# Attention scores of a hybrid decoder block on 8 cores: keys stored unsplit and split on chip, queries kept on chip, scores as three 64-row products with both maps side by side

## Chip, cores and metric

One Trainium2 chip; the kernel runs on all 8 cores at once, each core computing 256 of the 2048 output rows on its own. The metric is the device time in microseconds of the slowest core.

## What is computed (reference, cut)

One layer: an RMS norm, one input projection that feeds three token mixers (a gated DeltaNet, a differential attention, a short gated convolution), branch projections merged by sigmoid gates, an output projection, a norm and the residual. All in float32. The change is in the differential attention: 4 heads, two 64-wide score maps per head, values 128 wide.

```python
q = (q * DIFF_QK_DIM ** -0.5).reshape(bsz, seq, DIFF_HEADS, 2, DIFF_QK_DIM)   # DIFF_QK_DIM = 64
k = k.reshape(bsz, seq, DIFF_HEADS, 2, DIFF_QK_DIM)
s = jnp.einsum('bqhmd,bkhmd->bhmqk', q_blk, k)
s = jnp.where(dist >= 0, s - slopes[:, None, None, None] * dist, NEG_INF)
p = jax.nn.softmax(s, axis=-1)
p = p[:, :, 0] - lam * p[:, :, 1]
o = jnp.einsum('bhqk,bkhe->bqhe', p, v)
```

## The kernel before

Every product of the projections is made in three parts with a fast 32-bit matrix type (F32R): each operand is split into a high part (the value rounded to F32R, a copy on ScalarE) and a low part (the rest, a subtraction on GpSimd or VectorE), and high x high, high x low and low x high are added in PSUM (mm3, lines 952 to 954).

The order of the work is written out by hand for each engine; the engines meet only through semaphores, and each runs its own list strictly in order. The stages are:

- Units (FULL): keys and values of the DeltaNet and of the attention are projected for all 2048 positions, 128 features at a time in four blocks of 512 positions. The attention keys ("K", 16 blocks) and values ("V", 16 blocks) come last; their 32 blocks are called beats. During a beat TensorE also makes the transposes and the Gram product of one chunk of the DeltaNet, for which SyncE loads kT and dec and stores ktok_all and low_all (load_gram, store_ktok, store_low). The load of dec for one chunk waits until the store of low_all of an earlier one has landed (line 635). For each K block ScalarE copies the high part and stores it, GpSimd makes the low part (line 874) and ScalarE stores that too (k_parts, lines 1416 and 1424).
- Chunks: the DeltaNet recurrence over 16 chunks, with "own" blocks between (the projections of the core's own 256 rows, own_block). Four own blocks ("qa") are the queries; they are split on VectorE and stored (q_parts, line 615). The gate blocks go through two buffers gate_st and are stored by SyncE (store_own, line 619); the store must have landed before the buffer is written again.
- Attention: 8 items (4 heads x 2 tiles of 128 rows). While TensorE makes the scores of item j+1, it also makes the transposes of the probabilities of item j (turn_probs, L1201), their product with the values of item j-1 (weigh, L1215), and one or two own blocks. VectorE adds the ALiBi table and takes the maxima (biased, L2068), through three PSUM banks; ScalarE takes the exponentials (exps); VectorE inverts the sums (invert); GpSimd scales the second map and, for items 0 to 5, the ALiBi table for the next head (second_map, L930 and L926); VectorE combines the maps (combine, L1712 on s_buf); only then can the transposes of the item start. Head h+2's keys are loaded by SyncE in item 2h+1, behind the own loads of that item, of which the last waits for the item's last own block.
- Merge: branch products with the gates, output projection, norm.

In memory k_in has the high part of the keys in partitions 0 to 63 and the low part in 64 to 127, so one score block of 512 keys is two 128-row products, of the query's high and of its low part:

```python
for part in range(2):
    last = pe.matmul(bank[n % SCORE_BANKS][:, 0:w],
                     q_in[:, h, m, part, t * P:(t + 1) * P].bitcast(F32R),
                     k_in[h % 2][:, m, g * R:g * R + w].bitcast(F32R),
                     start=(part == 0), stop=(part == 1))
```

## Time and profile before

| | |
|---|---|
| time, median of 3 runs (lowest to highest) | 906.22 us (905.81 to 910.97) |
| profiled execution: span of the slowest core (core 2) | 916.5 us |
| its other cores | 888.0 to 900.7 us |
| TensorE busy (core 2) | 840.5 us, 92% |
| VectorE, ScalarE, GpSimd busy | 510.9, 353.7, 386.7 us |
| moved by DMA | 145.72 MB, 159 GB/s |
| chain that ended last | PE 60%, DMA 19%, DVE 11% |

The profile page is one execution on its slowest core, and the span runs from the first to the last instruction; the page shows no other time of that execution. A busy TensorE is one that has matmuls in its pipeline, so 92% says where it stood still, not how near it is to its peak. All rows below are of core 2.

### The profile page before, as it was taken

The numbers are of one execution on the slowest core, as the hardware profiler recorded it, in microseconds if no ns is written. First come the engines' busy times: TensorE is split into PE (matmuls) and PEld (weight loads), VectorE is DVE, ScalarE is ACT, GpSimd is POOL, SyncE is SP. The second block draws the span as 40 slices with busy tenths as digits, with TensorE's granted clock in tenths as the row PEclk, the third lists the DMA queues.
The fourth block names the chain that finished last, engine by engine and source line by source line (L and its number), as shares of the span: only waits on it lengthen the run. The fifth ranks groups of instructions, "written<-read, shape, count | busy, mean of one in ns | idle before, by whom it ended". The sixth has DMA issues, their size and how long they took to land.

```text
span 916.5 us, 13716 instructions; the slowest of 8 cores (888.0 to 916.5 us)
## 1 busy us (share of the span) xinstructions
PE 840.5 (92%) x5193; PEld 730.7 (80%) x5193; DVE 510.9 (56%) x938; ACT 353.7 (39%) x671; POOL 386.7 (42%) x227
## 2 busy tenths in 40 slices
PE   3999999999987979989989999999996799999787
PEld 2765888888866857868979999989985699999776
DVE  6987538666211249769543354545515575563793
ACT  5762113111544545300322333324334456655742
POOL 3871111120432424111455666647645386634560
PEclk9999999999989989999989999989997799999999
DMA  7431112116698779451797767656688655817941
GB/s 209 138 115 69 69 69 69 69 70 115 143 179 194 203 203 260 109 168 58 192 259 177 188 183 217 179 138 171 215 192 247 186 134 172 224 42 218 314 152 47
DMA packets 113730, 145.72 MB, mean 159 GB/s; under 512 B 32192, under 2 KB 80512, under 8 KB 110208
## 3 DMA queue, kind: packets, MB, share of 16 engines
q1 hardware_dynamic: 104944, 121.73, 49.3%
q10 hardware_dynamic: 8720, 23.11, 8.8%
q8 instruction: 42, 0.69, 0.3%
q14 instruction: 24, 0.20, 0.1%
HBM read 108.08 MB, written 36.73 MB: 158 GB/s over the span
## 4 chain that ended last, share of the span: by engine, by line
PE 60%; DMA 19%; DVE 11%; SPq 4%; issue 2%; ACT 2%; POOL 1%; DVEq 0%; ACTq 0%
PE bank L952 14%; PE bank L954 13%; PE bank L953 13%; PE bank L958 8%; DMA low_all<-dec 7%; DMA gates<-gate_st 5%; DVE xT_lo L1712 4%; PE bank L1180 2%; DVE inv_prod L1709 2%; PE bank L1215 2%; PE bank L979 2%; DMA stage<-x_pieces 2%; PE bank L1201 2%; DVE s_buf L1712 1%; SPq L653 1%
## 5 line engine op out<-in xcount | busy, mean ns | idle before, releaser
L828 POOL TENSOR_TENSOR w_r<-w_slot,w_r 128x1024 fp32r<-128x1024 f32 (+1 forms) x69 | 179.8, 2606 | 250.0 <-ACT w_r L1311 247.2
L952 PE MATMUL bank<-xT_hi,w_r 128*128 128x512 f32 x512 | 208.6, 407 | 20.9 <-DVE xT_lo L1712 16.1
L953 PE MATMUL bank<-xT_lo,w_r 128*128 128x512 f32 x512 | 203.0, 397 | 0.0
L954 PE MATMUL bank<-xT_hi,w_r 128*128 128x512 f32 x512 | 202.9, 396 | 0.0
L952 PE MATMUL bank<-xo_hi,w_r 128*128 128x256 f32 (+1 forms) x448 | 133.6, 298 | 11.2 <-DVE gate_st L1709 9.3
L1311 ACT ACTIVATE w_r<-w_slot 128x1024 fp32r<-128x1024 f32 (+1 forms) x73 | 74.5, 1040 | 178.0 <-DMA w_slot<-w_full 95.6
L952 PEld LDWEIGHTS bank<-xT_hi,w_r 128*128 128x128 f32 x512 | 98.6, 193 | 47.5 <-DVE xT_lo L1712 12.0
L953 PE MATMUL bank<-xo_lo,w_r 128*128 128x256 f32 (+1 forms) x448 | 129.0, 288 | 0.0
L954 PE MATMUL bank<-xo_hi,w_r 128*128 128x256 f32 (+1 forms) x448 | 128.7, 287 | 0.0
L954 PEld LDWEIGHTS bank<-xT_hi,w_r 128*128 128x128 f32 x512 | 98.3, 192 | 21.2
L953 PEld LDWEIGHTS bank<-xT_lo,w_r 128*128 128x128 f32 x512 | 98.8, 193 | 20.2 <-issue 0.7
L952 PEld LDWEIGHTS bank<-xo_hi,w_r 128*128 128x128 f32 x448 | 87.5, 195 | 13.9 <-issue 10.3
L953 PEld LDWEIGHTS bank<-xo_lo,w_r 128*128 128x128 f32 x448 | 87.7, 196 | 0.6 <-issue 0.2
L954 PEld LDWEIGHTS bank<-xo_hi,w_r 128*128 128x128 f32 x448 | 87.6, 196 | 0.0
L1712 DVE SCALAR_TENSOR_TENSOR stage<-raw,vec,stage 128x2048 f32<-128x2048 f32 x24 | 64.5, 2688 | 0.9
L828 POOL TENSOR_TENSOR raw<-raw,stage 128x512 fp32r<-128x512 f32 x16 | 17.5, 1094 | 92.7 <-ACT stage L1311 92.7
L1709 DVE TENSOR_TENSOR inv_prod<-inv_Tt,inv_L 128x2 f32<-128x2 f32 (+45 forms) x122 | 46.4, 420 | 9.2 <-DMA inv_L<-low_all 9.1
L1709 DVE TENSOR_TENSOR state<-state_d,bank 128x512 f32<-128x512 f32 x15 | 10.3, 688 | 70.4 <-PE bank L958 70.3
L2068 DVE CUSTOM_DVE_ANT_0 s_buf<-bank,alibi 128x512 f32<-128x512 f32 x64 | 40.2, 669 | 16.7 <-PE bank L1180 16.4
L1712 DVE SCALAR_TENSOR_TENSOR xT_lo<-stage,vec,xT_hi 128x512 fp32r<-128x512 f32 x32 | 47.5, 1540 | 2.3 <-ACT xT_hi L1311 2.2
L828 POOL TENSOR_TENSOR pairM<-low,consts 128x512 f32<-128x512 f32 x16 | 20.8, 1302 | 65.9 <-DMA ktok<-ktok_all 65.9
L828 POOL TENSOR_TENSOR wb_lo<-wb_raw,wb_hi 128x512 fp32r<-128x512 f32 x24 | 36.9, 1570 | 21.8 <-ACT wb_hi L1311 21.8
(213 smaller groups left out, 1490.9 us busy)
## 6 DMA issues: line engine op xcount, KB each, us to landing
w_slot<-w_own SPq DMA_DIRECT2D x56, 512.0 KB, 4.7
kv_saved<-stage ACTq DMA_DIRECT2D x8, 1024.0 KB, 4.0
k_in<-k_parts SPq DMA_DIRECT2D x8, 1024.0 KB, 14.0
w_slot<-w_full SPq DMA_DIRECT2D x15, 512.0 KB, 4.6
stage<-x_pieces SPq DMA_DIRECT2D x6, 1024.0 KB, 5.9
wb_raw<-w_branch SPq DMA_DIRECT2D x24, 256.0 KB, 6.4
kT<-kv_saved SPq DMA_DIRECT2D x16, 256.0 KB, 5.8
dec<-cum_rows SPq DMA_DIRECT2D x16, 256.0 KB, 5.7
```

The lines of the kernel that those rows point to most:

```text
L828: return pool.tensor_tensor(out_, a, b, op)
L952: pe.matmul(dst, lhs[0], rhs[0], start=first, stop=False)
L953: pe.matmul(dst, lhs[0], rhs[1], start=False, stop=False)
L954: return pe.matmul(dst, lhs[1], rhs[0], start=False, stop=last)
L958: last = pe.matmul(dst[:, h * P:(h + 1) * P], lhs[:, h, :], rhs[:, h, :], start=True, stop=True)
L979: last = pe.matmul(dst[0:4 * H, :], w_ab[:, k, :], x[:, k, cols], start=start, stop=stop)
L1180: last = pe.matmul(bank[n % SCORE_BANKS][:, 0:w], q_in[:, h, m, part, t * P:(t + 1) * P].bitcast(F32R), k_in[h % 2][:, m, g * R:g * R + w] ...
L1201: last = pe.transpose(dst[:, k * P:(k + 1) * P], s_buf[j % 2][:, 0, at:at + P], ident)
L1311: return act.activation(out_, in_, func, **kw)
L1709: return dve.tensor_tensor(out_, a, b, op)
L1712: return dve.scalar_tensor_tensor(out_, a, s, b, op0, op1)
L2068: dve.tensor_tensor_reduce(s_buf[p][:, m, g * R:g * R + w], bank[n % SCORE_BANKS][:, 0:w], alibi[:, t, g * R:g * R + w], 1.0, -3e38, ALU.a ...
```

## The change

Keys: the K blocks are evacuated and stored once, unsplit (k_saved, 256 KB a block); the copy on ScalarE and the subtraction on GpSimd in the beats go away. For each head one load of 1 MB brings k_raw; ScalarE makes k_hi, and k_lo is made in place of k_raw, by VectorE in four parts for head 0 (after the last chunk) and by GpSimd in two parts for heads 1 to 3 (at the start of item 2h-2, ahead of that item's second_map).

Queries: q_hl stays on chip; the four stores of 256 KB and the two loads of 1 MB go away.

Scores: per group of 512 keys six 64-row products, three for each map, the maps alternating in partitions 0 to 63 and 64 to 127 and in two banks. The order of the work follows: TensorE takes one group (both maps) at a time, VectorE has group 0 of item j+1 ahead of combine(j) and groups 1 to 3 behind it, ScalarE takes both exponentials after take_probs, and invert comes after the last own block of the item. Three banks stay.

```diff
@@ sync: keys, queries
-                for part in range(2):
-                    sp.dma_start(k_in[h % 2][part * QK_DIM:(part + 1) * QK_DIM, :, :], k_parts[part, h].rearrange(
-                        "(m c) r -> c m r", m=MAPS)).then_inc(k_ld[h % 2], 16)
+                sp.dma_start(k_raw[h % 2][:, :], k_saved[h]).then_inc(k_ld[h % 2], 16)
...
-                    for half in range(2):
-                        sp.dma_start(q_in[half * QK_DIM:(half + 1) * QK_DIM, :, :, :, :].rearrange("c h m t r -> c (h m) (t r)"),
-                                     q_parts.rearrange("h (m c) t r -> c (h m) (t r)", m=MAPS)).then_inc(A["q_ld"], 16)
                     load_keys(0)
@@ gpsimd, beats
-                if n < K_BEATS:
-                    part, high = raw[0][:, GDN_CONV - 1:][:, rb * R:(rb + 1) * R], stage[0][:, rb * R:(rb + 1) * R]
-                    pool.wait_ge(staged, len(CONVS) + n + 1)
-                    tt(part.bitcast(F32R), part, high, ALU.subtract).then_inc(k_low, 1)
@@ gpsimd, attention
+            def key_low(h):
+                n = h % 2
+                for part in range(2):
+                    cols = slice(part * SEQ // 2, (part + 1) * SEQ // 2)
+                    pool.wait_ge(A["k_hi"], RB + 2 * (h - 1) + part + 1)
+                    tt(k_lo[n][:, cols], k_raw[n][:, cols], k_hi[n][:, cols].bitcast(F32), ALU.subtract
+                       ).then_inc(A["k_lo"], 1)
...
             for j in range(ITEMS + 1):
+                if j % OWN_TILES == 0 and j // OWN_TILES + 1 < H:
+                    key_low(j // OWN_TILES + 1)
                 if j < ITEMS:
                     second_map(j)
@@ tensor, scores
+                    if t == 0:
+                        pe.wait_ge(A["k_lo"], g + 1 if h == 0 else RB + 2 * (h - 1) + g // 2 + 1)
+                    need(pe, A["biased"], n + MAPS - SCORE_BANKS)
+                    for qs, ks in ((0, k_hi), (0, k_lo), (1, k_hi)):
+                        for m in range(MAPS):
+                            rows = slice(m * QK_DIM, (m + 1) * QK_DIM)
+                            last = pe.matmul(bank[(n + m) % SCORE_BANKS][:, 0:w], q_hl[rows, h, qs, t * P:(t + 1) * P],
+                                             ks[h % 2][rows, g * R:g * R + w], start=(qs == 0 and ks is k_hi),
+                                             stop=(qs == 1))
@@ tensor, order in an item
                 if j + 1 < ITEMS:
-                    scores(j + 1, 0, range(SCORE_BANKS))
+                    scores(j + 1, [0])
                 own_block(owns[0])
                 if j + 1 < ITEMS:
-                    scores(j + 1, 0, range(SCORE_BANKS, RB))
+                    scores(j + 1, [1])
                 if j:
                     weigh(j - 1, range(TILES - TILES // RB))
                 if j + 1 < ITEMS:
-                    scores(j + 1, 1, range(SCORE_BANKS))
+                    scores(j + 1, [2])
                 if j < ITEMS:
                     turn_probs(j, early)
                 if j + 1 < ITEMS:
-                    scores(j + 1, 1, range(SCORE_BANKS, RB))
+                    scores(j + 1, [3])
@@ scalar, beats
-                if kind == "K":
-                    block_free(act, n)
-                    f(stage[0][:, cols].bitcast(F32R), raw[0][:, GDN_CONV - 1:][:, cols], ACT.Copy).then_inc(staged, 1)
-                    act.wait_ge(staged, len(CONVS) + n + 1)
-                    act.dma_start(k_parts[0, h, :, cols], stage[0][:, cols]).then_inc(stored[n % 2], 16)
+                act.dma_start((k_saved if kind == "K" else v_saved)[h, :, cols], stage[0][:, cols]
+                              ).then_inc(stored[n % 2], 16)
@@ scalar, attention
+            def key_high(h, parts):
+                act.wait_ge(k_ld[h % 2], 16 * (h // 2 + 1))
+                for part in range(parts):
+                    cols = slice(part * SEQ // parts, (part + 1) * SEQ // parts)
+                    f(k_hi[h % 2][:, cols], k_raw[h % 2][:, cols], ACT.Copy).then_inc(A["k_hi"], 1)
+            key_high(0, RB)
             delta_over(act)
...
+                if t == 0 and h + 1 < H:
+                    key_high(h + 1, 2)
                 for o in att_owns(j):
                     own_high(o + 2)
-                if j + 1 < ITEMS:
-                    exps(j + 1, 0)
...
                 if j + 1 < ITEMS:
-                    exps(j + 1, 1)
+                    for m in range(MAPS):
+                        exps(j + 1, m)
@@ vector, attention
+            def key_low(h):
+                for g in range(RB):
+                    cols = slice(g * R, (g + 1) * R)
+                    dve.wait_ge(A["k_hi"], g + 1)
+                    tt(k_lo[h][:, cols], k_raw[h][:, cols], k_hi[h][:, cols].bitcast(F32), ALU.subtract
+                       ).then_inc(A["k_lo"], 1)
...
             owns = att_owns(-1)
-            biased(0, 0)
+            key_low(0)
+            biased(0, [0])
             take_own(owns[0])
-            biased(0, 1)
+            biased(0, range(1, RB))
...
                 if j + 1 < ITEMS:
-                    biased(j + 1, 0)
+                    biased(j + 1, [0])
                 if j < ITEMS:
                     combine(j)
...
                 take_own(owns[0])
                 if j + 1 < ITEMS:
-                    biased(j + 1, 1)
+                    biased(j + 1, range(1, RB))
                 if t == 1 and h:
                     head_out(h - 1)
+                for o in owns[1:]:
+                    take_own(o)
                 if j + 1 < ITEMS:
                     invert(j + 1)
-                for o in owns[1:]:
-                    take_own(o)
```

## Rows read from the trace of the kernel before

**Rows 1.** Span and mean granted clock of a core
```profile
core 2: 916.5 us, clock 0.964
core 3: 894.5 us, clock 0.976
```

**Rows 2.** Busy us by stretch: PE, PEld, DVE, ACT, POOL; granted clock, DMA share, GB/s
```profile
240.00:360.00 120.00, 103.52 (x506) 86.03 (x505) 41.54 (x141) 57.20 (x223) 42.31 (x33) 0.93 0.86 195
680.00:700.00 20.00, 10.70 (x68) 9.90 (x67) 3.83 (x6) 3.81 (x5) 5.52 (x3) 0.74 0.94 231
740.00:810.00 70.00, 69.38 (x534) 65.97 (x534) 40.95 (x111) 43.44 (x60) 45.25 (x19) 1.00 0.65 170
```

**Rows 3.** Chain that ended last, in order of time: start us, us, what
```profile
267.30 7.81 DMA low_all<-dec
...
293.73 7.75 DMA low_all<-dec
...
655.54 0.89 PE bank L958 x8
656.43 0.60 PE bank L1159 x8
657.03 1.09 PE bank L958 x8
...
673.51 20.68 DMA gates<-gate_st
...
749.20 2.68 PE bank L1215 x24
751.88 1.37 PE bank L1180 x6
```

**Rows 4.** DMA from 230 to 370: queue, packets, MB, share of 16 engines; issues, landing
```profile
q10 hardware_dynamic: 4896, 9.70, 30.7%
k_parts<-stage ACTq DMA_DIRECT2D x16, 256.0 KB, 5.9
```

**Rows 5.** TensorE at the end of the chunks: start us, us [idle before and its releaser]
```profile
694.85 0.55 PE L952 MATMUL bank<-xo_hi,w_r 128*128 128x256 f32 x1 [9.30 <-DVE gate_st L1709]
...
699.86 1.52 PE L1180 MATMUL bank<-k_in,q_in 128*128 128x512 f32 x6
```

**Rows 6.** VectorE: the last step before attention, then combine of items 0, 2 and 7
```profile
700.40 2.25 DVE L1709 TENSOR_TENSOR y_own<-y_own,sz 128x1024 f32<-128x1024 f32 x1
...
720.97 3.72 DVE L1712 SCALAR_TENSOR_TENSOR s_buf<-s_buf,att_small 128x1920 f32<-128x1920 f32 x1
...
750.05 2.21 DVE L1712 SCALAR_TENSOR_TENSOR s_buf<-s_buf,att_small 128x1920 f32<-128x1920 f32 x1
...
825.97 2.35 DVE L1712 SCALAR_TENSOR_TENSOR s_buf<-s_buf,att_small 128x2048 f32<-128x2048 f32 x1 [0.99 <-POOL s_buf L930]
```

**Rows 7.** Instructions on s_buf: ns min/median/max, first and last start us
```profile
L2068 DVE CUSTOM_DVE_ANT_0 s_buf<-bank,alibi x64: 546/685/694, 702.7 to 819.5; 128x512 f32<-128x512 f32 x56, 128x384 f32<-128x384 f32 x8
L1311 ACT ACTIVATE s_buf<-s_buf,att_small x16: 1898/1948/2008, 705.4 to 821.4; 128x1920 f32<-128x1920 f32 x8, 128x2048 f32<-128x2048 f32 x8
...
L930 POOL TENSOR_SCALAR s_buf<-s_buf,att_small x8: 1875/1930/2003, 718.5 to 824.0; 128x1920 f32<-128x1920 f32 x4, 128x2048 f32<-128x2048 f32 x4
L1712 DVE SCALAR_TENSOR_TENSOR s_buf<-s_buf,att_small x8: 2208/2348/4321, 721.0 to 826.0; 128x1920 f32<-128x1920 f32 x4, 128x2048 f32<-128x2048 f32 x4
```

**Rows 8.** GpSimd, then ScalarE: start us, us: a low part, a table scaling, a high part
```profile
746.61 2.40 POOL L828 TENSOR_TENSOR w_r<-w_slot,w_r 128x1024 fp32r<-128x1024 f32 x1
...
755.42 1.91 POOL L926 TENSOR_SCALAR alibi<-alibi 128x2048 f32<-128x2048 f32 x1 [0.90 <-DVE att_small L2068]
...
744.63 1.06 ACT L1311 ACTIVATE w_r<-w_slot 128x1024 fp32r<-128x1024 f32 x1 [0.36 <-PE bank L954]
```

**Rows 9.** SyncE: issue of head 2's keys (item 1)
```profile
744.94 1.24 SPq L623 DMA_DIRECT2D k_in<-k_parts  x2
```

**Rows 10.** Loads of v_in, 1 MB each (L627): landing in us
```profile
DMA to landing us min/median/max: 6.3/7.0/7.6
```

More of the change, by code:

```diff
@@ L304, in build @@
         qa_x = room("qa_x", [P, OWN])
-        qa_hi = [room(f"qa_hi{n}", [P, 2, OWN], F32R) for n in range(2)]
         sc_c, sc_x, sc_y = room("sc_c", [P, OWN_W]), room("sc_x", [P, OWN_W]), room("sc_y", [P, OWN])
@@ L324, in build @@
         DELTA_END = room.at
-        room = Room(ATT_ROOM)
-        q_in = room("q_in", [P, H, MAPS, 2, OWN])
+        room = Room(Q_AT + 4 * H * OWN * 4)
         K_AT = room.at
-        k_in = [room("k_in0", [P, MAPS, SEQ])]
+        k_raw, k_hi = [room("k_raw0", [P, SEQ])], [room("k_hi0", [P, SEQ], F32R)]
         V_AT = room.at
@@ L334, in build @@
         K1_AT = room.at
-        k_in.append(room("k_in1", [P, MAPS, SEQ]))
+        k_raw.append(room("k_raw1", [P, SEQ]))
+        k_hi.append(room("k_hi1", [P, SEQ], F32R))
+        k_lo = [nc.alloc_sbuf_tensor_at(f"k_lo{n}", [P, SEQ], F32R, offset=at) for n, at in enumerate((K_AT, K1_AT))]
         VR_AT = room.at
@@ L479, in block_stored @@
         def block_stored(n):
-            pairs = [32 if FULL[BEATS[m][0]][0] == "K" else 16 for m in range(n % 2, n + 1, 2)]
-            return stored[n % 2], so_far[n % 2] + sum(pairs)
+            return stored[n % 2], so_far[n % 2] + 16 * (n // 2 + 1)
         def block_free(e, n):
@@ L533, in early_over @@
             e.wait_ge(Q["decayed"], 2 * OWN_TILES)
-            for n in range(2):
-                e.wait_ge(qa_st[n], 16 * H // 2)
         def delta_over(e):
@@ L1169, in turn_bank, with scores @@
                 return bank[3 + n % 2]
-            def scores(j, m, groups):
+            def scores(j, groups):
                 h, t = j // OWN_TILES, j % OWN_TILES
-                if t == 0 and m == 0 and groups[0] == 0:
-                    pe.wait_ge(k_ld[h % 2], 32 * (h // 2 + 1))
                 for g in groups:
-                    n = scores_before(j) + m * item_groups(j) + g
+                    n = scores_before(j) + MAPS * g
                     w = min(R, item_blocks(j) * P - g * R)
-                    need(pe, A["biased"], n - SCORE_BANKS + 1)
-                    for part in range(2):
-                        last = pe.matmul(bank[n % SCORE_BANKS][:, 0:w],
-                                         q_in[:, h, m, part, t * P:(t + 1) * P].bitcast(F32R),
-                                         k_in[h % 2][:, m, g * R:g * R + w].bitcast(F32R),
-                                         start=(part == 0), stop=(part == 1))
-                    last.then_inc(A["score"], 1)
+                    if t == 0:
[7 more added lines that the diff above has]
+                                             stop=(qs == 1))
+                            if qs == 1:
+                                last.then_inc(A["score"], 1)
             def turn_values(h, groups):
@@ L1226, in _ @@
             pe.wait_ge(Q["rs"], OWN_TILES + 1)
-            pe.wait_ge(A["q_ld"], 32)
+            pe.wait_ge(qa_done, H)
             owns = att_owns(-1)
-            scores(0, 0, range(SCORE_BANKS))
+            scores(0, [0])
             own_block(owns[0])
-            scores(0, 0, range(SCORE_BANKS, RB))
-            scores(0, 1, range(RB))
+            scores(0, range(1, RB))
             early, late = range(RB // 2), range(RB // 2, RB)
@@ L1749, in take_block @@
                         dve.wait_ge(conv_done, CONVS.index(before_in_slot(u)) + 1)
-                    if kind == "K" and u > BEAT_UNIT:
-                        block_free(dve, BEATS.index((u, rb)))
                 if kind == "ab":
@@ L2063, in biased @@
                         dve.wait_ge(A["turn"], turns_to_probs(j - 2))
-                for g in range(groups):
-                    n = scores_before(j) + m * groups + g
+                for g in groups:
                     w = min(R, item_blocks(j) * P - g * R)
-                    dve.wait_ge(A["score"], n + 1)
-                    dve.tensor_tensor_reduce(
-                        s_buf[p][:, m, g * R:g * R + w], bank[n % SCORE_BANKS][:, 0:w], alibi[:, t, g * R:g * R + w],
-                        1.0, -3e38, ALU.add, ALU.max, top[p][:, m, g:g + 1]).then_inc(A["biased"], 1)
-                dve.wait_ge(A["biased"], scores_before(j) + (m + 1) * groups)
-                dve.tensor_reduce(neg_top[p][:, m:m + 1], top[p][:, m, 0:groups], AX.X, ALU.max, negate=True
-                                  ).then_inc(A["top"], 1)
+                    for m in range(MAPS):
+                        n = scores_before(j) + MAPS * g + m
+                        dve.wait_ge(A["score"], n + 1)
+                        dve.tensor_tensor_reduce(
+                            s_buf[p][:, m, g * R:g * R + w], bank[n % SCORE_BANKS][:, 0:w], alibi[:, t, g * R:g * R + w],
+                            1.0, -3e38, ALU.add, ALU.max, top[p][:, m, g:g + 1]).then_inc(A["biased"], 1)
+                if groups[-1] == item_groups(j) - 1:
+                    dve.wait_ge(A["biased"], scores_before(j + 1))
+                    for m in range(MAPS):
+                        dve.tensor_reduce(neg_top[p][:, m:m + 1], top[p][:, m, 0:item_groups(j)], AX.X, ALU.max,
+                                          negate=True).then_inc(A["top"], 1)
             def invert(j):
```

51 lines of the change are left out of this document (18 added, 33 removed).

## Prediction

> **What bounds the kernel now.** I read the cores first [rows 1]: core 2 is 22 us longer than core 3 at a slightly lower clock, and its span of 916.5 us is 10 us above the median of 906.2. The sum below is therefore made of differences within core 2, and the total is put on the median. Then the stretches [rows 2]. TensorE is the engine that sets the pace, and three stretches that the change touches differ in kind. From 240 to 360, the beats of the K blocks, it is busy for 103.5 of 120 us at a clock of 0.93: about 16.5 us of standing still, and about 7 us lost to the slower of its two clock levels (1.2 instead of 2.4 GHz) that follows a stop. From 680 to 700, where the chunks end, it is busy for half the time. From 740 to 810, in the attention items, it is busy for 69.4 of 70 us at full clock: there it is full.
>
> The chain tells who holds it [rows 3]. In the beats the link that comes again and again is the store of low_all, 7.8 us, because the next load of dec waits for its landing; the DMA share there is 0.86 [rows 2], and ScalarE's queue, which stores the keys, has its part in it [rows 4]. At 673.5 a store of one gate block takes 20.7 us: it is queued behind the two query loads and the two key loads, 4 MB, and 4 MB in 20.7 us is some 200 GB/s. TensorE's last own block waits 9.30 us for the buffer that this store holds [rows 5].
>
> The items are seen best in VectorE's combine [rows 6]: item 0 at 720.97, item 2 at 750.05, item 7 at 825.97, seven periods in 105.0 us, 15.0 each.
>
> **The change part by part: the beats.** Beside the 256 KB each of kT, dec, ktok and low_all a K beat has two key stores of 256 KB, and one of them goes: 16 of 32, 4.2 MB. ScalarE's queue moved 9.70 MB there in 30.7% of 140 us, 43 us of all engines, so 4.2 MB cost 18.6 us of them [rows 4], spread over 16 beats 1.2 us each. A beat lasts about 8 us (the 7.8 of that store and its issue) and has 0.86 x 8 = 6.9 us of DMA [rows 2]; 5.7 are left. The store of low_all has no more than these to queue behind, so its 7.8 us should shrink in the same proportion, to 6.4. That is 1.4 us a beat, for those beats that it holds, and no more than the 16.5 + 7 us that TensorE loses. The other beats are held by the inverse on VectorE or by loads, and some of the gain is given back to the next wait. I take 10 us; the ends are 4 (only half the beats gain) and 17. The copies on ScalarE and GpSimd that go were waited for by stores alone.
>
> **The end of the chunks.** With 1 MB ahead of it in place of 4, the gate store takes some 5 to 7 us and has landed before the own block wants the buffer. The 9.30 us go, and with them the slow clock: the block took from 694.85 to 699.86, 5.0 us [rows 5], and 2.5 at the full level. The first scores could start 12 us earlier (ends 9 and 13).
>
> **The start of attention.** Call T the end of that own block. Before, scores start at once and combine of item 0 at T + 21.1 (699.86 to 720.97) [rows 5, 6]. Now VectorE must first finish the 2.25 us multiplication (0.4 for the own block ahead of it) and then make four low parts of 128x512, half of those 2.25 us each, 4.5 together [rows 6]: T + 7.2. The eight score blocks at 0.69 [rows 7], taken in turns with TensorE through three banks at about 1.6 for each group, end at T + 13.7; two exponentials at 1.95 and some 0.2 for the read of the sum and two pairs of value copies in between and behind, T + 20.4; then head 1's keys, which have landed: half a high part 1.06, two low parts on GpSimd 4.8, the ALiBi table 1.9, the scaled map 1.9 [rows 7, 8]: T + 30. That is 9 us later than before (ends 4 and 13).
>
> **The scores.** Today a score product of 512 columns takes 1.37 / 6 = 0.23 us, four for a group with both maps, 0.92 [rows 3]. Three pairs, if the halves of the array work at the same time, are 0.69. No row shows two products side by side; the nearest are the eight 64-row products of L1159 (0.60), after which the same eight L958 products take 1.09 instead of 0.89 [rows 3]: 0.2 us at the change back to 128 rows. So a group costs 0.69 + 0.2 = 0.9 if side by side, and 6 x 0.23 + 0.2 = 1.6 if not. I take 0.9: no gain on 32 groups. The Trainium skill speaks against the change at this very place: TensorEngine Tiling, Key Properties, says that a change of tiling mode drains TensorE, and here each group makes two changes; the 0.2 us agree with it in kind, so by the row and by the rule a group is 0.9. The page also says that tiles run in parallel, which no row here can show; without a drain a group would be 0.69 by it.
>
> **The items.** The new order makes a longer loop. From the end of combine(j): VectorE's first block of group 1, 0.7; TensorE's group 2 0.9, early transposes 8 x 0.11 (the rate of L1215 [rows 3]) 0.9, group 3 0.9; VectorE's last two blocks 1.4; both exponentials, which now come together, 4.3; the scaled map 1.9; combine(j+1) 2.35 [rows 7]: 13.4, and some 1.6 for the maxima, the inversions, a turn of ScalarE's own copies and a dozen handovers. So 15, where TensorE has 15 of work: both are due at the same time, and nothing is gained. In items with a head's values (2 and 4) TensorE waits some 2 us more, because take_values now stands behind two exponentials: 18 for the period behind them.
>
> In items 2 and 4 something worse is in line. ScalarE begins them with key_high of the next head, and waits there for keys that SyncE can issue only behind item 1's (3's) last own block. Before, that issue is at 744.94 and combine(2) at 750.05 [rows 6, 9], and nobody needs these keys for another item. Now the issue is some 4 us ahead of the moment at which combine could start, and ahead of combine come: the landing, 7.0 as v_in of the same size [rows 10]; half a high part 1.06; on GpSimd two low parts 4.8, then the table 1.9 and the scaled map 1.9 [rows 7, 8], for key_low stands ahead of second_map. That is 16.7, so combine is 12.7 us late, 13 with the handovers. On TensorE group 2 of item j+1 is queued behind this (its bank is freed by VectorE behind combine), and everything after it. What it can do in the meantime is one own block, two groups and the weigh products (2.68 [rows 3]), already counted in the 15. Two periods are then 28. With half the landing they are 24, with the slowest combine (4.3 [rows 7]) and the slowest landing 31.
>
> Seven periods: 15 + 28 + 18 + 28 + 18 + 15 + 15 = 137 against 105: 32 us longer (ends 22 and 40). The slow clock after two stops of over 10 us may add 2.
>
> **Nothing:** the four query stores ran under a full TensorE; y_hi and post_w only move to other addresses; the merge is as before.
>
> **Sum:** - 10 - 12 + 9 + 32 = + 19 us: 906 + 19 = 925.
>
> **The rivals.**
> 1. The halves don't work at the same time. For it: no row shows it. A group is 1.6, two groups stand in the loop, 1.4 us an item and ten in all: 935.
> 2. The beats don't get faster: dec, kT and the inverse hold them just as well. For it: only part of the chain there is low_all. 925 + 8 = 933.
> 3. The other side: the keys of heads 2 and 3 do not hold combine. This would be so if the landing, the high and low parts and the table fitted into the time that TensorE fills with other work, about 7 us behind its last own block (two groups, an own block, weigh); my 16.7 would have to be below some 8. Then 26 us of the 32 stay away: 899; if head 1's keys cost nothing either, 894. Against it: four of the five terms are measured rows.
>
> **How the numbers follow.** Forecast 925 (915 to 932 on its own terms): 0.5. Rivals 1 and 2, alone or together, 932 to 943: 0.3. Rival 3, 890 to 908: 0.13. Something slower still: 0.07. The range leaves out most of rival 3 and the last: 907 to 943. Within 1% (897 to 915) is no change that a measurement here would tell. Faster by over 1%: 0.08; within: 0.14; slower: 0.78.
>
> **What would show it.** After the chunks TensorE should have no wait for gate_st of over 2 us. In the beats the chain's stores of low_all should be near 6 us. On VectorE combine of items 2 and 4 should come 28 us after those of items 1 and 3, with ScalarE idle before k_hi on the DMA of k_raw, GpSimd's two subtractions of 128x1024 directly ahead of the table and the scaled map, and TensorE idle for over 10 us ahead of a score group. Score pairs: starts some ns apart if side by side, 0.2 us apart if not. The forecast is wrong if keys land before ScalarE asks for them, or if the beats give back over 17 us.

## The result and the profile after

The changed kernel takes 954.5 us (median of 4 runs, 947.5 to 962.4) against 906.0 us (902.9 to 911.0) of the kernel before on the same chip: ratio 1.049, 95% interval 1.043 to 1.056, some 45 us slower. The forecast was 925, the range ended at 943. The direction was right, and the chain of the keys came as described; the periods of the items that have no keys in them did not, and they took the time out of the range. (Ratios leave out executions in which one half of the chip ran at a lower clock and the medians of the times don't, so that the two can differ a little; the profile of e2 below is of such an execution, and its undisturbed cores 0 to 3 have 109.8 us for the beats and 124.5 for the items.) Every core is longer, here the slowest and the shortest of the profiled execution (span, granted clock), of before see [rows 1]:

```profile
core 1: 945.7 us, clock 0.958
...
core 3: 931.3 us, clock 0.964
```

Where the time went is read best from fixed marks that every core's timeline has: the transposes of kT (the beats), the products of the recurrence (the chunks), the start of the multiplication of y_own by sz, the eight combines, the end of the span. The table gives the median over the 8 cores in us; "to combine 0" runs from the last product of the chunks to the start of the first combine, "items" from the first combine to the eighth.

| | beats | beats to chunks | chunks | to combine 0 | items | rest | span | time, ratio to before |
|---|---|---|---|---|---|---|---|---|
| before | 117.5 | 107.5 | 188.8 | 52.1 | 104.8 | 88.6 | 896.5 | 906.0 |
| after | 111.0 | 108.4 | 188.0 | 52.3 | 154.5 | 87.2 | 937.2 | 954.5, 1.049 |

The items have all of it. Of the 52.3 us to combine 0, the end of the chunks has 19.4 (before 30.7) and the start of attention 32.9 (before 21.4): a gain of 11.3 and a loss of 11.5.

The busy time by stretch after, core 1 (columns as in [rows 2]): the beats lost part of their stops and the items gained more.

```profile
240.00:360.00 120.00, 111.50 (x562) 94.12 (x561) 51.00 (x166) 54.69 (x229) 28.02 (x18) 0.96 0.75 184
...
740.00:760.00 20.00, 6.41 (x30) 4.39 (x29) 7.53 (x11) 4.74 (x6) 14.75 (x6) 0.58 0.04 15
760.00:810.00 50.00, 34.38 (x253) 29.24 (x254) 21.51 (x48) 21.19 (x29) 24.61 (x10) 0.84 0.29 95
```

TensorE is busy for 6.4 of 20 us where it was full before, and in the 50 us that follow its granted clock is 0.84. Item 2 shows why. The rows are the timelines of SyncE's queue, ScalarE, GpSimd, VectorE and TensorE one after the other (start us, us, what, and in brackets the idle time before and what ended it):

```profile
733.59 0.43 SPq L616 DMA_DIRECT2D k_raw<-k_saved  x1
...
739.64 2.00 ACT L1309 ACTIVATE k_hi<-k_raw 128x1024 fp32r<-128x1024 f32 x2 [4.85 <-DMA k_raw<-k_saved]
...
740.78 4.65 POOL L817 TENSOR_TENSOR k_lo<-k_raw,k_hi 128x1024 fp32r<-128x1024 f32 x2 [13.73 <-ACT k_hi L1309]
745.41 1.89 POOL L910 TENSOR_SCALAR alibi<-alibi 128x2048 f32<-128x2048 f32 x1
747.28 1.86 POOL L914 TENSOR_SCALAR s_buf<-s_buf,att_small 128x1920 f32<-128x1920 f32 x1
749.11 6.56 POOL L817 TENSOR_TENSOR w_r<-w_slot,w_r 128x1024 fp32r<-128x1024 f32 x2
...
720.40 4.43 DVE L1703 SCALAR_TENSOR_TENSOR s_buf<-s_buf,att_small 128x2048 f32<-128x2048 f32 x1 [0.73 <-POOL s_buf L914]
...
749.17 4.28 DVE L1703 SCALAR_TENSOR_TENSOR s_buf<-s_buf,att_small 128x1920 f32<-128x1920 f32 x1 [12.62 <-POOL s_buf L914]
...
737.92 2.94 PE L1214 MATMUL bank<-probsT,v_rows 128*128 128x128 f32 x24
754.45 0.80 PE L1179 MATMUL bank<-k_hi,q_hl 64*128 64x512 f32 x2 [13.59 <-DVE att_small L2063]
```

The order is the one forecast: the keys are issued late, ScalarE waits 4.85 us for them, GpSimd makes both low parts ahead of table and scaled map, VectorE waits 12.62 us for the scaled map, and TensorE 13.59 us for a bank. From the combine at 720.40 to the one at 749.17 it is 28.8 us. But two things were not in the forecast. Combine takes 4.28 us, and GpSimd's w_r starts beside it, at 749.11 against 749.17. And TensorE, when it goes on, is slow. The chain of the same core has its six products of a group and its eight transposes twice, first at the higher, then at the lower clock level:

```profile
725.91 0.97 PE bank L1179 x6
726.88 1.02 PE bank L1200 x8
...
754.45 1.65 PE bank L1179 x6
756.10 1.90 PE bank L1200 x8
```

The groups themselves are as costed. Three pairs start 0.33 and 0.23 us apart, and the two products of a pair ("x2") start within 11 ns of each other; a group takes 0.9 us against 0.92 before [rows 3]:

```profile
680.60 0.50 PE L1179 MATMUL bank<-k_hi,q_hl 64*128 64x512 f32 x2
680.93 0.40 PE L1179 MATMUL bank<-k_lo,q_hl 64*128 64x512 f32 x2
681.16 0.40 PE L1179 MATMUL bank<-k_hi,q_hl 64*128 64x512 f32 x2
```

The beats. First the chain, in which three stores of low_all take 5.5 to 6.7 us where the rows of before had 7.8 [rows 3]:

```profile
288.17 5.68 DMA low_all<-dec
...
295.16 5.54 DMA low_all<-dec
...
301.62 6.71 DMA low_all<-dec
```

Then the DMA from 230 to 370: ScalarE's queue moved 6.03 MB in place of 9.70 [rows 4].

```profile
q10 hardware_dynamic: 2880, 6.03, 13.0%
...
low_all<-dec SPq DMA_DIRECT2D x15, 256.0 KB, 5.7
```

The chain picks the long stores of one core. Over all 16 stores of a core the median landing was 4.8 to 6.1 us before and is 5.3 to 5.9 now, so the stores themselves hardly became faster. What shrank is the idle time of TensorE ahead of the products of kT: 8.7 to 17.4 us on the eight cores before, 3.2 to 8.5 now. The groups of core 2 before and of core 1 after, each the longest core of its execution (busy us, mean ns | idle us and what ended it):

```profile
L1026 PE MATMUL bank<-consts,kT 128*128 128x128 f32 x64 | 11.0, 299 | 17.4 <-DMA kT<-kv_saved 13.2 <-ACT bank L1311 4.2
...
L1022 PE MATMUL bank<-consts,kT 128*128 128x128 f32 x64 | 10.3, 286 | 8.5 <-DMA kT<-kv_saved 6.5 <-ACT bank L1309 2.0
```

### The profile page after: what moved, and what is told of

Same layout as the page of the kernel before. It is cut to its first block, busy times and chain, and to the rows that moved or that the text cites. A ratio compares the mean times of both kernels' runs of the same rounds, so it can differ in the third digit from the quotient of the medians.

```text
span 945.7 us, 13816 instructions; the slowest of 8 cores (931.3 to 945.7 us)
## 1 busy us (share of the span) xinstructions
PE 839.0 (89%) x5257; PEld 719.8 (76%) x5257; DVE 516.8 (55%) x942; ACT 350.7 (37%) x665; POOL 385.7 (41%) x217
## 4 chain that ended last, share of the span: by engine, by line
PE 55%; DVE 14%; DMA 11%; issue 7%; ACT 4%; POOL 4%; SPq 4%; DVEq 0%; ACTq 0%; POOLq 0%
PE bank L948 12%; PE bank L949 12%; PE bank L950 12%; PE bank L954 8%; DVE xT_lo L1703 5%; DMA low_all<-dec 4%; PE bank L1179 2%; DVE inv_prod L1700 2%; DMA ktok_all<-ktok_a 2%; PE bank L975 2%; PE bank L1200 1%; ACT s_buf L1309 1%; DVE inv_Tt L1880 1%; SPq L645 1%; DMA k_raw<-k_saved 1%
## 5 line engine op out<-in xcount | busy, mean ns | idle before, releaser
L817 POOL TENSOR_TENSOR w_r<-w_slot,w_r 128x1024 fp32r<-128x1024 f32 (+1 forms) x69 | 182.2, 2641 | 274.9 <-ACT w_r L1309 272.1
L948 PE MATMUL bank<-xT_hi,w_r 128*128 128x512 f32 x512 | 206.9, 404 | 21.3 <-DVE xT_lo L1703 17.2
L948 PE MATMUL bank<-xo_hi,w_r 128*128 128x256 f32 (+1 forms) x448 | 132.6, 296 | 2.7 <-POOL w_r L817 2.7
L950 PE MATMUL bank<-xo_hi,w_r 128*128 128x256 f32 (+1 forms) x448 | 126.3, 282 | 0.0
L949 PEld LDWEIGHTS bank<-xT_lo,w_r 128*128 128x128 f32 x512 | 97.8, 191 | 19.5 <-issue 0.7
L948 PEld LDWEIGHTS bank<-xo_hi,w_r 128*128 128x128 f32 x448 | 85.3, 190 | 7.8 <-issue 3.7
L950 PEld LDWEIGHTS bank<-xo_hi,w_r 128*128 128x128 f32 x448 | 85.2, 190 | 0.0
L1179 PE MATMUL bank<-k_hi,q_hl 64*128 64x512 f32 (+1 forms) x128 | 32.4, 498 | 52.4 <-DVE att_small L2063 46.1
L1179 PEld LDWEIGHTS bank<-k_hi,q_hl 64*128 64x128 f32 x128 | 14.2, 213 | 60.5 <-DVE att_small L2063 42.3
L1703 DVE SCALAR_TENSOR_TENSOR s_buf<-s_buf,att_small 128x1920 f32<-128x1920 f32 (+1 forms) x8 | 32.4, 4054 | 37.7 <-POOL s_buf L914 37.7
L2063 DVE CUSTOM_DVE_ANT_0 s_buf<-bank,alibi 128x512 f32<-128x512 f32 (+1 forms) x64 | 40.5, 669 | 22.2 <-PE bank L1179 21.9
L817 POOL TENSOR_TENSOR dec<-dec,consts 128x512 f32<-128x512 f32 x16 | 21.1, 1321 | 76.8 <-DMA dec<-cum_rows 76.7
L1700 DVE TENSOR_TENSOR inv_prod<-inv_Tt,inv_L 128x2 f32<-128x2 f32 (+45 forms) x122 | 43.6, 397 | 10.3 <-DMA inv_L<-low_all 10.2
```

The source lines that it names most:

```text
L817: return pool.tensor_tensor(out_, a, b, op)
L948: pe.matmul(dst, lhs[0], rhs[0], start=first, stop=False)
L949: pe.matmul(dst, lhs[0], rhs[1], start=False, stop=False)
L950: return pe.matmul(dst, lhs[1], rhs[0], start=False, stop=last)
L1179: last = pe.matmul(bank[(n + m) % SCORE_BANKS][:, 0:w], q_hl[rows, h, qs, t * P:(t + 1) * P], ks[h % 2][rows, g * R:g * R + w], start=(qs ...
L1700: return dve.tensor_tensor(out_, a, b, op)
```

## The experiments

The theory behind the experiments: the 50 us of the items are three things, the keys that stand ahead of combine (forecast), a combine that is blocked by GpSimd's next subtraction (not forecast), and the lower clock behind the stops. The rivals: that only the size of the key chain was off, or that the loop of one item is too long by itself.

**e1, the keys' load issued ahead of the own loads of item 2h+1.**

```diff
+                if t == 1 and 0 <= h < H - 2:
+                    sp.wait_ge(A["score"], scores_before(j + 1))
+                    load_keys(h + 2)
                 for o in att_owns(j):
                     store_own(o - 1)
                     load_own(o + 4)
```

> The changed kernel with one move on SyncE: the keys of heads 2 and 3 are loaded at the start of items 1 and 3, ahead of the own loads. Theory (keys hold combine): ScalarE's two waits for k_raw, 5.0 us each, go, combine of items 2 and 4 comes 5 us earlier each, the time falls by 10 us from about 950. Rival (these waits are hidden behind something else, such as the lost clock or TensorE's own work): 0 to 3 us.

**e2, GpSimd's low parts of the keys at the end of the even item.**

```diff
-                if j % OWN_TILES == 0 and j // OWN_TILES + 1 < H:
-                    key_low(j // OWN_TILES + 1)
                 if j < ITEMS:
                     second_map(j)
                 for o in att_owns(j):
                     own_low(o + 2)
+                if j % OWN_TILES == 0 and j // OWN_TILES + 1 < H:
+                    key_low(j // OWN_TILES + 1)
```

> The changed kernel with one move on GpSimd: key_low of the next head comes last in items 0, 2 and 4, behind the scaled map and the own low parts. Loads and high parts stay. Theory: combine no longer waits for keys; the 28.8 us periods of VectorE's combine fall to about 17, combine of item 0 comes 8 us earlier, 31 us in all: about 919. ScalarE, still held by its high parts, may give back 2 to 4. Rival (the longer loop, not the keys, is what costs): less than 12 us.

**e3, GpSimd waits for combine before it goes on to the own block's low part.** Nothing else is changed.

```diff
                 if j < ITEMS:
                     second_map(j)
+                    pool.wait_ge(A["probs"], j + 1)
```

> The changed kernel, but GpSimd's own low parts wait until combine of the item is done, so that no GpSimd work lies beside combine. Theory (combine takes 4.3 in place of 2.35 us because GpSimd starts its low part in the same moment): seven combines fall to 2.35 us, the time falls by 10 to 13 us. Rival (combine is off the path, or is slow for another reason such as its operands): combine stays at 4.3 or the time stays the same.

**e4, each K block stored twice.** The second copy is read by nobody; what the kernel computes is unchanged.

```diff
                 act.dma_start((k_saved if kind == "K" else v_saved)[h, :, cols], stage[0][:, cols]
                               ).then_inc(stored[n % 2], 16)
+                if kind == "K":
+                    act.dma_start(k_extra[h, :, cols], stage[0][:, cols]).then_inc(stored[n % 2], 16)
```

> The changed kernel with each K block stored twice, the second time into an unused tensor: the DMA traffic of the beats is that of before, without the copies on ScalarE and GpSimd. Theory (the 6 us that the beats gained came from 4.2 MB less to store): the beats, measured from the first to the last transpose of kT, go from a median of 111 us back to 117, and the time rises by 6 us. Rival (the gain came from the copies that went): 111 stays, 0 to 2 us.

What the four gave (medians over the cores as above; the seven periods from combine to combine; the ratio with its interval). The kernel before had 900.5 us beside them:

| | beats | to combine 0 | items | periods | time | ratio to before |
|---|---|---|---|---|---|---|
| before | 117.5 | 52.1 | 104.8 | 13.1 15.5 17.0 14.5 17.1 14.5 12.9 | 906.0 | |
| after | 111.0 | 52.3 | 154.5 | 18.4 28.8 21.9 28.6 22.0 16.6 18.0 | 954.5 | 1.049 (1.043 to 1.056) |
| e1 | 106.1 | 52.2 | 143.1 | 18.5 23.9 21.5 23.7 21.4 16.6 17.2 | 936.8 | 1.041 (1.033 to 1.048) |
| e2 | | 44.4 | 123.6 | 15.0 18.9 19.0 16.8 18.9 16.8 17.2 | 923.7 | 1.021 (1.010 to 1.031) |
| e3 | 107.8 | 52.1 | 144.0 | 16.5 26.9 20.2 28.7 19.8 16.6 15.5 | 933.8 | 1.036 (1.028 to 1.043) |
| e4 | 132.3 | 52.3 | 153.3 | | 976.0 | 1.084 (1.077 to 1.090) |

e1: the waiting for the landing is gone. ScalarE has k_hi without a wait, the two periods are 23.9 and 23.7 in place of 28.8 and 28.6, and the items are 11.4 us shorter where 10 were expected. GpSimd's two low parts still stand ahead of the map, and the combine still starts beside w_r, 730.40 against 730.34, for 4.28 us (timelines of ScalarE, GpSimd and VectorE, core 1):

```profile
720.82 2.00 ACT L1309 ACTIVATE k_hi<-k_raw 128x1024 fp32r<-128x1024 f32 x2
...
721.95 4.71 POOL L817 TENSOR_TENSOR k_lo<-k_raw,k_hi 128x1024 fp32r<-128x1024 f32 x2 [8.77 <-ACT k_hi L1309]
726.63 1.90 POOL L910 TENSOR_SCALAR alibi<-alibi 128x2048 f32<-128x2048 f32 x1
728.50 1.86 POOL L914 TENSOR_SCALAR s_buf<-s_buf,att_small 128x1920 f32<-128x1920 f32 x1
730.34 6.57 POOL L817 TENSOR_TENSOR w_r<-w_slot,w_r 128x1024 fp32r<-128x1024 f32 x2
...
730.40 4.28 DVE L1703 SCALAR_TENSOR_TENSOR s_buf<-s_buf,att_small 128x1920 f32<-128x1920 f32 x1 [7.72 <-POOL s_buf L914]
```

e2 is the largest single step, 31 us of items and 8 us to combine 0, with no change to the load: what made the keys expensive was above all their place in GpSimd's list. Its time is 923.7 us where 919 was expected. Not all of the 31 us are the keys': on core 1 four combines are long where the changed kernel had seven, which at 2 us each may be some 6 us of them.

e3: the wait gives the median combine 2.0 us back, and the items 10.5 us, so the rival is out. The combines of the changed kernel in one row, ns minimum, median, maximum:

```profile
L1703 DVE SCALAR_TENSOR_TENSOR s_buf<-s_buf,att_small x8: 2351/4283/4426, 701.6 to 856.5; 128x1920 f32<-128x1920 f32 x4, 128x2048 f32<-128x2048 f32 x4
```

And those of e3:

```profile
L1704 DVE SCALAR_TENSOR_TENSOR s_buf<-s_buf,att_small x8: 2217/2282/2352, 696.7 to 840.5; 128x1920 f32<-128x1920 f32 x4, 128x2048 f32<-128x2048 f32 x4
```

e4 brings back the bytes of before, and the beats get longer than before, 132 us, where the same bytes took 117.5; neither the theory (117) nor its rival (111) has that. So it doesn't price the bytes alone: both stores now leave one buffer, one right behind the other, where before the second left another buffer a beat later. On the profiled core the store of low_all lands in 6.5 us in the median (after 5.7, before 6.3). That the beats get longer with a second key store is shown; how much of the gain of the change is bytes, and how much the copies that went, is not.

**e6, e7, e8, e9: the waits taken out one after the other.** e6 has e1, e2 and e3 together, with ScalarE's key_high behind take_probs. e7 adds groups 0 and 1 ahead of combine. e8 adds the first half of the values between the exponentials. e9 adds key_low(0) ahead of the multiplication by sz. The core of the edits:

```diff
@@ e7, vector
-                    biased(j + 1, [0])
+                    biased(j + 1, [0, 1])
...
-                    biased(j + 1, range(1, RB))
+                    biased(j + 1, range(2, RB))
@@ e8, scalar
-                    for m in range(MAPS):
-                        exps(j + 1, m)
+                    exps(j + 1, 0)
+                    if t == 0 and h:
+                        take_values(h, early)
+                    exps(j + 1, 1)
@@ e9, vector
+            key_low(0)
             then(tt(y_c, y_c, sz[:, :, :], ALU.mult))
-            key_low(0)
             biased(0, [0])
```

> Three moves together: the keys' load is issued ahead of the own loads of item 2h+1, both halves of the split (ScalarE's high part, GpSimd's low part) stand at the end of the even item in place of its beginning, and GpSimd waits for combine before it makes the own block's low part. Theory (the items are long because keys stand ahead of combine, and because combine runs beside a GpSimd subtraction at 4.28 us in place of 2.35): no period has a key step in it, each combine takes 2.35 us, and TensorE has no wait over 10 us; the seven periods, 154.5 us in all in the changed kernel and 123.6 where only the low part was moved, come to 111, and the time to about 908. Rival A (GpSimd's own low parts, now started 2 us later, make the own blocks late): combine 2.35 us, but TensorE waits some 2 us for w_r in each item, periods stay at 17 to 18, items 120, time 918. Rival B (the slow combine has nothing to do with GpSimd's next work): combine stays at 4.3 us, items 120.

> As the one before, and VectorE takes groups 0 and 1 of item j+1 ahead of combine(j), in place of group 0 alone. Theory (the loop from combine to combine is 13.4 us of work and handovers against 15 of TensorE, so the order is at the edge): two blocks of 0.7 us leave the loop, which becomes shorter than TensorE's work by over 2 us; periods without values are those of TensorE, 15; items 106 to 108, time 3 to 5 us below the one before. Rival (the periods are set by something other than this loop, such as own blocks waiting for GpSimd): items unchanged within 1 us.

> As the one before, and ScalarE copies the first half of a head's values between the two exponentials, in place of behind both. Theory (TensorE's turned values wait for banks that ScalarE frees only behind 4.3 us of exponentials, in items 2, 4 and 6): the waits of TensorE behind turned values shrink by some 2 us in each of three items, items 4 to 6 us shorter. Rival (exponential 1 is pushed back by the 1.1 us of copies, and combine with it): no change, or 3 us longer.

> As the one before, and VectorE makes head 0's four low parts ahead of the 2.25 us multiplication of y_own by sz, in place of behind it. Theory (the start of attention is a chain of VectorE's low parts, a group, an own block, then three groups): TensorE's first group and own block are over by the time that VectorE is free, combine of item 0 comes 2 to 3 us earlier. Rival (VectorE's eight blocks are the chain from the multiplication on, wherever that stands, and TensorE's own block only fills it): 0 to 1 us.

The kernel before had 904.9 us beside these four.

| | to combine 0 | items | periods | time | ratio to before |
|---|---|---|---|---|---|
| e6 | 44.5 | 126.0 | 18.9 14.7 21.5 17.2 21.1 18.3 15.5 | 918.2 | 1.018 (1.011 to 1.025) |
| e7 | 46.9 | 123.8 | 17.9 14.9 23.7 14.9 24.5 14.9 13.4 | 916.4 | 1.015 (1.010 to 1.019) |
| e8 | 46.6 | 122.9 | 18.0 14.9 22.9 14.9 22.9 14.9 14.4 | 918.4 | 1.017 (1.014 to 1.021) |
| e9 | 43.7 | 124.0 | 19.2 14.9 22.9 14.9 22.9 14.9 14.4 | 914.7 | 1.007 (1.003 to 1.011) |

e6 missed its 908: the items are no better than in e2. Its combine is 2.28 us in the median, so rival B is out. Rival A has the right time, 918, by chance: in the items of core 1 TensorE waits 7.0 us for the banks of turned values and 4.1 us for k_lo, and not for w_r. e7 tells the periods apart: those without a key step or values are now 14.9, TensorE's own work, and the other three are long, so the items missed their 106 to 108. Two periods fell from 17.2 and 18.3 to 14.9, so the loop of 13.4 us and handovers was indeed at the edge there; the third and the fifth grew by 2.2 and 3.4 us, and the time of e7 can't be told from that of e6. e8 gained 0.9 us of the 4 to 6 expected, and no time that can be told. e9 gained the 3 us it was to gain. Item 0 of e9 showed what was wrong with my own repair. The timelines of ScalarE, GpSimd and TensorE, core 1:

```profile
691.15 2.00 ACT L1310 ACTIVATE k_hi<-k_raw 128x1024 fp32r<-128x1024 f32 x2
693.04 1.99 ACT L1310 ACTIVATE s_buf<-s_buf,att_small 128x2048 f32<-128x2048 f32 x1
...
692.27 4.68 POOL L817 TENSOR_TENSOR k_lo<-k_raw,k_hi 128x1024 fp32r<-128x1024 f32 x2 [4.39 <-ACT k_hi L1310]
696.93 1.91 POOL L910 TENSOR_SCALAR alibi<-alibi 128x2048 f32<-128x2048 f32 x1
698.94 1.98 POOL L914 TENSOR_SCALAR s_buf<-s_buf,att_small 128x2048 f32<-128x2048 f32 x1
...
694.68 0.80 PE L1180 MATMUL bank<-k_hi,q_hl 64*128 64x512 f32 x2 [3.95 <-POOL k_lo L817]
```

The high part stood ahead of both exponentials, and the low part ran into the next table and map. ScalarE and GpSimd both had been idle for over 4 us in the middle of the same item.

**e10, e11, e12: the keys in the gaps.** key_high goes back to the start of the even item, GpSimd makes one half of the low part and VectorE the other, behind its last block. e11 also squares the finished head between the exponentials.

```diff
@@ e10, vector
+                if t == 0 and h + 1 < H:
+                    n, cols = (h + 1) % 2, slice(SEQ // 2, SEQ)
+                    dve.wait_ge(A["k_hi"], RB + 2 * h + 2)
+                    tt(k_lo[n][:, cols], k_raw[n][:, cols], k_hi[n][:, cols].bitcast(F32), ALU.subtract
+                       ).then_inc(A["k_lo2"], 1)
@@ e12, gpsimd
+                    if j % OWN_TILES == 0 and j // OWN_TILES + 1 < H:
+                        key_low(j // OWN_TILES + 1)
                     pool.wait_ge(A["probs"], j + 1)
-                    if j % OWN_TILES == 0 and j // OWN_TILES + 1 < H:
-                        key_low(j // OWN_TILES + 1)
```

> As the kernel that makes head 0's low parts first, but the keys of heads 1 to 3 are split in the gaps that its trace shows: ScalarE's high part at the start of the even item again (the keys have landed by then), GpSimd's half of the low part between the scaled map and its wait for combine, the other half on VectorE behind its last block. Theory (the periods that are still 19.2 and 22.9 us long against 14.9 of the others are long because the high part, 2.0 us, stands ahead of both exponentials, and the low part, 4.7 us, ahead of the table and the scaled map): the first period falls to 15.5, the two of 22.9 to 18, all seven from 124.0 to 110, the time from 912 to about 899. Rival (these periods are long because of the head's values, whose copies TensorE waits for): first period shorter by 3.5, the other two by 1 at most, time 907.

> As the one before, and ScalarE squares the finished head between the two exponentials, in place of behind both. Theory (TensorE waits 2.1 us ahead of the sum of squares, in three items): these waits shrink to the copy of the second half of the values, 1 to 1.2 us gained in each of three items, time 3 us less than the one before. Rival (combine is set by the second exponential, which the 0.4 us of squares pushes back): no change within 1 us.

In e10 and e11, other than the first text says, GpSimd's half stood behind the wait for combine. e12 puts it where the text has it.

> As the kernel with the squares between the exponentials, but with GpSimd's half of the low part where the theory of the two before put it, between the scaled map and the wait for combine (there it stands behind that wait). Theory (GpSimd is idle for 3 to 5 us between the scaled map and combine, so the 2.4 us of low part fill a gap, and the own block's low part and the next table come 2.4 us earlier): the two late starts of TensorE ahead of a score group in item 1, 2 us, go; items 113.3 to 111, time 2 us less or unchanged within 0.5%. Rival (the low part reaches into combine, which then takes 4.3 us in place of 2.35 in three items): 4 to 6 us longer.

| | beats | to combine 0 | items | periods | time | ratio to before |
|---|---|---|---|---|---|---|
| e10 | 115.8 | 43.4 | 113.0 | 14.1 15.7 19.5 14.9 19.5 14.9 14.4 | 906.6 | 0.995 (0.992 to 0.999) |
| e11 | 113.8 | 43.7 | 113.3 | 14.1 15.5 19.5 14.9 19.5 14.9 14.7 | 904.8 | 0.991 (0.987 to 0.995) |
| e12 | 109.2 | 43.4 | 113.4 | 14.0 16.0 19.5 14.9 19.5 14.9 14.7 | 900.1 | 0.992 (0.988 to 0.996) |

The kernel before had 907.6 us beside e10 and e11, and 904.6 beside e12. The items of e10 fell by 11 us where 14 were expected (to 113.0, not 110). The two periods with keys and values fell by 3.4 us each, which rules out the rival that allowed them 1; the time was 906.6 where 899 was expected. Against the kernel before, e11 and e12 are faster by 0.4 to 1.3%. The squares and the place of GpSimd's half changed no period by more than 0.5 us, so each missed the 2 to 3 us it was to give. The stretch of [rows 2] in e11, core 1: the clock is full again, TensorE busy for 65.7 of 70 us.

```profile
740.00:810.00 70.00, 65.70 (x527) 58.36 (x527) 37.11 (x81) 41.85 (x64) 34.53 (x18) 1.00 0.41 132
```

## Why the prediction was off, point by point

- **Beats: - 10 forecast, - 6.5 measured.** The size is within the bounds of 4 and 17, but the step behind it was not the one priced. I had scaled the long stores of low_all in the chain of the slowest core, 7.8 to 6.4 us; over all stores the landing hardly moved, and TensorE's gain is at its waits for kT. From 240 to 360 us TensorE was busy for 103.5 to 111.3 of the 120 us on the eight cores before, and for 111.5 to 116.8 after. The 6.5 us are one profile against one: in the kernels of the experiments, whose beats have the same instructions (e4 apart), these beats took 106.1 to 115.8 us, all below the 117.5 of before.
- **End of the chunks: - 12 forecast, - 11.3 measured.** The wait of 9.30 us [rows 5] is gone. TensorE's only long wait there is for k_lo, 6.28 us, which belongs to the next term.
- **Start of attention: + 9 forecast, + 11.5 measured.** The same steps in the same order. The excess is mainly 0.75 us of the multiplication by sz, which took 3.00 us and not 2.25, and an own block behind group 0, for which VectorE waits 2.36 us and which my 1.6 a group had left out. The 4.5 us of the four low parts came out, at 4.51, by luck: one took 2.71 us and three 0.68 (lines below).
- **The scores: nothing forecast, nothing measured.** Rival 1 is out, the products of a pair start together. A group is 0.9 us and not the 0.69 of three products, which leaves 0.2 us for the two changes of shape. The Trainium skill, TensorEngine Tiling, Key Properties, says that tiles run in parallel and that a change of mode drains TensorE; the starts agree with the first, and the 0.2 us agree in kind with the second.
- **The items: + 32 forecast, + 49.7 measured. This is the step that failed.** The two key periods came as forecast; nearly all of the miss is in the other five, forecast as 15, 18, 18, 15 and 15 us and measured as 18.4, 21.9, 22.0, 16.6 and 18.0. The step failed in the term "combine(j+1) 2.35" and, by an amount not measured apart, in "the slow clock after two stops of over 10 us may add 2". Combine had 2348 ns in the median but 4321 at most [rows 7], and item 0's had 3.72 [rows 6]; I took the large value for the upper bound alone, without asking what makes a combine long. The rows had the answer. In item 2 GpSimd's first w_r begins at 746.61 for 2.40 us [rows 8] and is over when VectorE, which has score blocks ahead of it, comes to combine at 750.05 [rows 6]; GpSimd's second begins just behind that combine, and there it is GpSimd that waits. In the new order VectorE has only group 0 ahead of combine and then waits for the scaled map, so combine starts at the end of the map, and w_r starts there too, 0.06 us ahead of it. Seven of eight are long now, where three were before (3.72, 3.62 and 4.32 us). e3, with that overlap alone taken away, gets 10.5 us back. The rest of the miss, 144.0 in e3 against 137 forecast, is 7 us: six of e3's periods are 0.5 to 2.2 us longer than mine, and those behind a stop have TensorE at the lower clock, where a group takes 1.65 us for 0.97 and eight transposes 1.90 for 1.02. How the 7 us divide between these was not measured apart.
- **The key chain in items 2 and 4: 28 forecast, 28.8 and 28.6 measured.** It fits best, and partly by luck: the landing took 6.03 us where I had 7.0, and the slow combine that I hadn't counted made up for it. In e3, without that combine, the two periods are 26.9 and 28.7, so it was worth 2 us in the first and nothing in the second. e1, with the keys loaded early, took 5 us off each; e2, with the low parts moved and the load left, took 10 and 12.
- **Rival 2,** that the beats gain nothing, did not come true: every profile of the new beats is shorter than that of before. (The 933 left 2 of my 10 us in; with none it would have been 935.)
- **Rival 3, the other side,** was wrong about this kernel as built, and right about what it named: with the keys fitted into gaps (e10 to e12, which change some orders beside it) the items are 113, 8 or 9 us above before, and the time comes to 900 to 907. That this is near the 899 of the rival is partly chance: in e12 the stretch to combine 0 is 8.7 us shorter than before, where the forecast and this rival had 12 - 9 = 3.

The mechanism behind the slow combine is visible in the rows of item 2 of the changed kernel. GpSimd starts w_r at 749.11, VectorE combine at 749.17. The row of 6.56 us is two subtractions, of 2.33 us and, from 751.59 on, of 4.09 us. If combine begins to work when the first ends, at 751.44, its 4.28 us end at 753.45, 2.0 us after that. If the second then begins to work at 753.45, some 2.3 us more end at 755.7, and 749.11 + 6.56 is 755.67; the pair took 6.56 us where in e3, behind combine, it takes 4.9. So one waits for the whole of the other, in both directions. Before, combine mostly came first, and GpSimd paid; item 3, core 2 (timelines of VectorE and GpSimd):

```profile
767.09 2.34 DVE L1712 SCALAR_TENSOR_TENSOR s_buf<-s_buf,att_small 128x2048 f32<-128x2048 f32 x1
...
767.26 4.43 POOL L828 TENSOR_TENSOR w_r<-w_slot,w_r 128x1024 fp32r<-128x1024 f32 x1 [1.04 <-ACT w_r L1311]
```

The same is seen at the start of attention. Of head 0's four low parts the first ran beside a w_r, and the multiplication by sz, 3.00 us in the changed kernel, took 1.21 in e9, where no GpSimd instruction lies beside it. So the 2.25 us that I had priced both with were already a row of two engines (the changed kernel, then e9; ns minimum, median, maximum):

```profile
L1700 DVE TENSOR_TENSOR k_lo<-k_raw,k_hi x4: 676/678/2712, 672.4 to 676.2; 128x512 fp32r<-128x512 f32 x4
...
L1701 DVE TENSOR_TENSOR y_own<-y_own,sz x1: 1212/1212/1212, 664.3 to 664.3; 128x1024 f32<-128x1024 f32 x1
```

The Trainium skill, SBUF — State Buffer, section "SBUF: two separate sides", says the same: a VectorE instruction with two SBUF inputs and a GpSimd instruction that reads SBUF contend for an exclusive pair of ports, and the one that starts second is blocked until the first is done. By it, with the durations of this trace, a combine is some 2.33 + 2.35 = 4.7 us at the most, and the seven long ones of core 1 took 4.24 to 4.43.

What the last 8 us of the items are isn't settled. Against before the two periods with values are 19.5 in place of 17.0 and 17.1 in e11, the last is 14.7 in place of 12.9, the first 14.1 in place of 13.1. TensorE has a wait of 1.87 us ahead of the sum of squares in such a period, which may account for most of its excess; it was not taken away.

## What to carry to other kernels

Work that is moved from a stage with room into one where an engine is full has to be laid into gaps that the trace shows, and on each engine: with the key split at the head of two lists this change cost 5%, and moving the split into idle stretches took the items from 124.0 to 113.0 us (e9 to e10). The kernels that end up some 0.8% faster than before (e11, e12) have other moves in them as well: GpSimd's wait for combine, two groups ahead of it, and head 0's low parts first. When an operation's row has a maximum near twice its median, ask what ran beside the long one before you pick a value; if it is a neighbour on VectorE or GpSimd, a change of order can turn the maximum into the rule. Where two engines wait for each other like this, it matters which of them starts first, by less than 0.1 us here. And price a stop with the lower clock behind it.

## What the hardware showed that I had not expected

- A combine on VectorE that starts 0.06 us behind a subtraction on GpSimd takes 4.28 us, and the two subtractions around it take 6.56; 2.28 and 4.9 us when they are kept apart. With combine first by 0.17 us it takes 2.34 us and the subtraction 4.43. A single wait of GpSimd for combine gave 10.5 us.
- Products of 64 rows in the two halves of the array start together, and three pairs of 512 columns with the change of shape on both sides take 0.9 us.
- A second store of 256 KB from the same buffer, right behind the first, made 16 beats 21 us longer, where taking away one of two stores from different buffers, with the copies that fed them, had made them 6.5 us shorter.
